# Adding the squares of six layer norms on VectorE, one chunk behind the value sums, instead of on GpSimd

### What is the reference?

```python
def gated_post_norm(z, y, mm, slot, g, b):
    return layer_norm(DEEPNORM_ALPHA * z + mm[:, 3 * slot + 2] * y, g, b)
```

### What does the change do?

GpSimd no longer adds squares. VectorE does it inside `sum_z`, after the value sum of chunk c, for the squares of chunk c - 1. At the first split chunk, group 0, the chunk before is added over all 512 tokens; group 1 of that chunk adds nothing. TensorE and ScalarE keep their code, their order and their waits.

```diff
-            def add_squares(m):
-
-                for c, w in z_order(m):
-                    if 0 < c < KC - 1:
-                        cols = slice(0, T if m < 4 else SEQ) if w is None else slice(w * SEQ, (w + 1) * SEQ)
-                        g0 = w or 0
-                        pool.wait_ge(s["sq_ready"], SQ_AT[m, c, g0])
-                        if c > 1:
-                            pool.wait_ge(s["s2_added"], S2_AT[m, c, g0] - 1)
-                        g.tensor_tensor(sum2[:, cols], sum2[:, cols], sq[:, c % 2, cols],
-                                        ALU.add).then_inc(s["s2_added"], 1)
...
-            add_squares(0)
...
@@ sum_z, behind the add to sum1 @@
+                if c == SPLIT_FROM[m] and ws[0] == 0:
+                    add_squares(m, c - 1, 0, slice(0, T))
+                elif c > 1 and c != SPLIT_FROM[m]:
+                    add_squares(m, c - 1, ws[0], cols)
+
+            def add_squares(m, c, w, cols):
+
+                dve.wait_ge(s["sq_ready"], SQ_AT[m, c, w])
+                if c > 1:
+                    dve.wait_ge(s["s2_added"], S2_AT[m, c, w] - 1)
+                V.tensor_tensor(sum2[:, cols], sum2[:, cols], sq[:, c % 2, cols], ALU.add).then_inc(s["s2_added"], 1)
```

More of the change, by code:

```diff
@@ L775, in _ @@
             pool.dma_start(bound[:], bound_d).then_inc(s["gla_in"], 16)
-            add_squares(1)
-            add_squares(2)
             pool.wait_ge(s["ada_turned"], turned_before(5))
             pool.dma_start(rope[:], rope_d[:, 0:2 * SEQ]).then_inc(s["odd_in"], 16)
-            add_squares(3)
-            add_squares(4)
-            add_squares(5)
         @block.scalar
```

### What does the profiler show before the change?

One profiled execution on the slowest core, in us unless ns is written; L12 is line 12 of the kernel. 1 busy time (PEld: TensorE's weight loads), 2 busy tenths in 40 slices (PEclk: granted clock), 3 DMA queues, 4 the chain that ended last, 5 costly groups with the idle time before them and its releaser, 6 DMA issues. The chain is left out here.

```text
span 1702.5 us, 23528 instructions
## 1 busy us (share of the span) xinstructions
PE 1669.5 (98%) x9103; PEld 1405.4 (83%) x9103; DVE 1178.6 (69%) x1852; ACT 708.6 (42%) x1157; POOL 71.1 (4%) x59
## 2 busy tenths in 40 slices
PE   7999999999999999999999999999999999999997
PEld 4788888889887889888888898888888888888886
DVE  5577958887576876778633376879466787776767
ACT  4543232224645436422222247322322267665453
POOL 1000000001000020000000020000000110100001
PEclk8999999999999999999999999999999999989998
DMA  9665546632321231655332233554466342245653
GB/s 316 240 210 173 161 152 230 205 94 86 101 78 59 69 135 50 203 181 165 119 99 86 84 128 133 191 177 151 159 219 198 92 148 75 75 140 168 207 167 110
DMA packets 86853, 248.37 MB, mean 146 GB/s; under 512 B 8836, under 2 KB 24869, under 8 KB 86742
## 3 DMA queue, kind: packets, MB, share of 16 engines
q1 hardware_dynamic: 86360, 245.98, 44.0%
q0 software_dynamic: 160, 0.46, 0.1%
q10 hardware_dynamic: 222, 0.43, 0.1%
HBM read 245.79 MB, written 1.05 MB: 145 GB/s over the span
## 5 line engine op out<-in xcount | busy, mean ns | idle before, releaser
L1257 DVE TENSOR_TENSOR w_lo<-raw,w_hi 128x1024 fp32r<-128x1024 f32 (+1 forms) x338 | 381.7, 1129 | 158.8 <-ACT w_hi L817 152.0
L2066 PE MATMUL bank<-a_both,w_hi 128*128 128x512 f32 (+1 forms) x1200 | 462.7, 386 | 0.8 <-DVE tmp_b L1510 0.5
L2067 PE MATMUL bank<-a_both,w_lo 128*128 128x512 f32 (+1 forms) x1200 | 460.8, 384 | 0.0
L2068 PE MATMUL bank<-a_both,w_hi 128*128 128x512 f32 (+1 forms) x1200 | 460.7, 384 | 0.0
L817 ACT CAST w_hi<-raw 128x1024 fp32r<-128x1024 f32 (+1 forms) x338 | 320.6, 955 | 160.4 <-DMA raw<-in_dram 149.8
L2066 PEld LDWEIGHTS bank<-a_both,w_hi 128*128 128x128 f32 x1200 | 225.8, 188 | 46.5 <-DVE mix L1837 1.2
L2068 PEld LDWEIGHTS bank<-a_both,w_hi 128*128 128x128 f32 x1200 | 225.9, 188 | 44.6
L2067 PEld LDWEIGHTS bank<-a_both,w_lo 128*128 128x128 f32 x1200 | 226.0, 188 | 44.2
L1275 DVE SCALAR_TENSOR_TENSOR acc<-ada,scol,acc 128x1024 f32<-128x1024 f32 x189 | 234.9, 1279 | 5.7 <-DMA ada<-in_dram 3.5
L2066 PE MATMUL bank<-h_both,w_hi 128*128 128x512 f32 (+1 forms) x473 | 183.6, 388 | 0.3 <-DVE w_lo L1257 0.3
L2068 PE MATMUL bank<-h_both,w_hi 128*128 128x512 f32 (+1 forms) x473 | 182.9, 387 | 0.0
(11 more groups left out here) (334 smaller groups left out, 2250.1 us busy)
## 6 DMA issues: line engine op xcount, KB each, us to landing
raw<-in_dram SPq DMA_DIRECT2D x229, 512.0 KB, 3.7
ada<-in_dram SPq DMA_DIRECT2D x120, 512.0 KB, 4.0
raw<-in_dram SPq DMA_DIRECT2D x64, 384.0 KB, 3.1
raw<-in_dram SPq DMA_DIRECT2D x64, 320.0 KB, 2.9
first<-in_dram SPq DMA_DIRECT2D x32, 256.0 KB, 7.0
first<-in_dram SPq DMA_DIRECT2D x8, 512.0 KB, 8.5
hz<-in_dram SPq DMA_DIRECT2D x4, 512.0 KB, 7.6
out_dram<-hz SPq DMA_DIRECT2D x8, 128.0 KB, 1.7
```

What stands on the lines that cost most here:

```text
L1257: V.tensor_tensor(lo_of(n)[:, 0:cols], raw[:, n % RING, 0:cols], hi_of(n)[:, 0:cols].bitcast(F32), ALU.subtract).then_inc(s["lo_ready"], 1)
L2066: pe.matmul(dst, w_at(0), x_at(0), start=first, stop=False, skip_group_check=shared)
L2067: pe.matmul(dst, w_at(1), x_at(0), start=False, stop=False, skip_group_check=shared)
L2068: return pe.matmul(dst, w_at(0), x_at(1), start=False, stop=last, skip_group_check=shared)
```

### How fast was the old version?

| | |
|---|---|
| three runs | 1703.91, 1703.57, 1702.48 us; median 1703.57 us |
| the profiled execution | 1704.33 us, of which span 1702.5 us |
| mean granted TensorE clock | 0.989 |
| TensorE matmuls | 98% of the span, 9103 instructions |
| VectorE | 69%, 1852 instructions |
| ScalarE | 42%, 1157 instructions |
| GpSimd | 4%, 59 instructions |

### What happened to the run time?

Change in run time: +0.16%.

| | before | after |
|---|---|---|
| median of 22 runs each | 1702.84 us | 1704.65 us |
| ratio, 95% interval | | 1.0016 (1.0009 to 1.0023) |
| span of the profiled execution | 1702.5 us | 1701.5 us |
| VectorE instructions | 1852 | 1893 |
| GpSimd instructions | 59 | 18 |

The changed kernel is slower by 0.16%, which is 2.7 us of 1702.84 (1.5 to 3.9 us). That ratio is not the one of the two medians in the table, which are 1.8 us apart. The forecast's difference, 3.8 us, stands just inside the interval. Its time, 1707.4 us, is 2.8 us too high, and the measured 1704.65 us lies at the lower edge of its range, 1704.6 us.

The account below looks back on a forecast made before the run. TensorE's matmuls fill 98% of the span, so VectorE matters only where TensorE waits. Terms 0.81 + 0.81 + 0.6 + 0.46 + 0.1 + 0.68 + 0.34 = 3.8 us on 1703.57 gave 1707.4 us, range 1704.6 to 1710.8 us.

Parts of the forecast that it names:

- Norms 4 and 5: Chains at these norms' ends: chunk 6's add (0.34 us) and L2138 (0.47 us) come in unhidden, +0.81 us each.
- C: Step in norms 4 and 5 from chunk 7's gated add to the last square sum; +0.81 us each was forecast.
- Chunk 7 of norm 4: VectorE's longer rounds in norm 4 were to stay hidden by 0.2 us, so chunk 7 starts no later.
- D: Step in norms 4 and 5 from chunk 7's gated add to the spread; 5.21 and 5.20 us before.
- Norm 1: VectorE is behind: 2.8 us of adds in, 2.6 us of hold-ups out; +0.68 us in group 0, +0.34 in group 1.
- Norms 0, 2 and 3, group 0: The square sum is ready later, so L2138 starts later: +0.2 us each, +0.6 us in all.
- A: Step from TensorE's first matmul of the last chunks to group 0's last square sum.
- What is removed: GpSimd's 41 adds go; VectorE's relief, at worst 1.1 us per add, was to pay only in norm 1.
- Rival 2: Stalls of norms 0, 2 and 3 close; norms 4, 5 and part of norm 1 remain: 2.3 us, 1705.9 us, chance 0.22.
- Group 1: Second group of norms 0, 2 and 3: L2138 later by 0.46 us in norm 3, 0.05 us each in norms 0 and 2.
- A fall of the clock: TensorE's granted clock dropping to 0.50 after waits, as in norm 1, group 1: 1.7 us each; no change was forecast.
- Rival 1: One or two more clock falls beside the sums, +1.7 to 3.4 us: 1709 to 1711 us, chance 0.17.

Follow-up runs that it names:

- swap: The changed kernel with TensorE's value sum matmuls put before the square sum's; ratio to the kernel before 1.0003 (0.9991 to 1.0016).
- after2: A repeat of the changed kernel with no edit, profiled again to test the clock; no time of its own is given.
- after3: Another repeat of the changed kernel with no edit, profiled again to test the clock; no time of its own is given.
- noadd: The changed kernel with no engine adding the squares of chunks 1 to 6, as the floor; no time given, 10.16 to 10.17 us for A in norms 0, 2, 3.
- best: VectorE adds squares up to chunk 5 in norms 0, 2 and 3 only, GpSimd the rest; ratio to the kernel before 1.0003 (0.9994 to 1.0011).
- before2: A repeat of the kernel before with no edit, profiled again to test the clock; no time of its own is given.

### Why was the prediction right?

**Norms 4 and 5.** +0.81 us each was forecast for C, and 0.78 and 0.77 us measured; swap splits it into 0.33 us for the add and 0.44 us for L2138, where the sum had 0.34 and 0.47 us. Chunk 7 of norm 4 was hidden, with 0.27 us of VectorE's idle time left, where the sum had 0.2 us. One part was missing: D grew by 0.77 to 1.19 us in the three profiles of after, 1.9 us for both norms together on average, and not by 1.55 us. Both kernels have a stretch at a granted clock of 0.50 behind these sums. In norm 4 it began at 1493.8 us in before, when the last square sum's matmuls (1493.39) were mostly done. In after it began at 1491.6, with the same matmuls (1491.47) only just started: they took 0.88 us, where they took 0.60 us before. In norm 4 of after2 and after3 that stretch began only about 5 us behind chunk 7's gated add, and D grew by 0.77 us, as C did.

**Norm 1.** Forecast +0.68 and +0.34 us, measured +0.61 and +0.36 us. Chunk 7's value sum came 0.13 us later, as forecast (9.77 us behind the first matmul of the last chunks, 9.64 before), so the balance of 2.8 us in against 2.6 us out held; noadd shows that the part that goes out was worth nothing by itself.

**Norms 0, 2 and 3, group 0.** Here a term failed. The forecast was +0.2 us each; A is unchanged, 10.36 us. The wait is there: after stands 0.2 us over the floor of 10.16 us. But so does before, for another reason. The step that failed was "What is removed", which gave the relief from GpSimd a worth only in norm 1. It did pay there, against the adds that came in. But it was also worth 0.2 us in each of norms 0, 2 and 3, where TensorE had been waiting for a weight split in the last chunks. That relief pays the new wait back, three times: 0.6 us of the 3.8. Rival 2 had nearly the right place, but the stalls don't close, they are balanced. The forecast also counted 0.12 us for a weight load between the answer and the first matmul; in norm 1 of after, L2131 starts 0.05 us after the add's end (631.22 + 0.42, 631.69).

**Group 1.** Norm 3 +0.46 forecast, +0.35 measured; norms 0 and 2 +0.05, and +0.02 measured.

**The total.** With the measured steps the sum is 3.3 us and not 3.8; the times say 2.7 us (1.5 to 3.9). The ratio, 1.0016, is on the near side of the 0.2% bound, where the forecast's sum stood on the far side: of its two chances, 0.56 and 0.42, the smaller one came. Nor do the times tell the forecast from rival 2, whose 2.3 us are in the interval as well; only the steps do. The absolute time was off by 2.8 us, of which 0.7 us are the base: the median of three runs, 1703.57 us, became 1702.84 us with 22. That 1704.65 us is inside the range at all, by 0.05 us, is luck.

A fall of the clock was priced at 1.7 us and costs 1.3 us in norm 1. Whether the change alters how often it comes was taken as no, and stays open. Rival 1's new falls in norms 0, 2 and 3 came in no profile.

Two things stay open. Between the steps' 3.3 us and the 2.7 us of the times there may be nothing, as the interval holds both, or the rarer fall in norm 1. And a stage whose code the change doesn't touch has two paces, 3 us apart (below). The faster one was seen only in the kernel before, in two of three profiles. That is as much as the whole effect, so the part of the times that it makes isn't known.

### What carries over to other kernels?

When a sum moves to a faster engine, look at where its **last** term lands in that engine's order, and not at the total: most of the 41 adds here cost nothing, and the two at the end of the bare chains cost over half of the loss, because the slow engine had run beside the chain of waits and the fast one is part of it. A consumer that waits for several sums should take first the one that is ready first. Here that is an exchange of two blocks of code. And before calling the relief of one engine from another worthless, look for gaps in the matmul pace behind a weight split, even when no wait is listed there.

### What did the runs show of the hardware?

The 0.2 us that TensorE lost at 395.50 to 395.94 stand in no list of waits of this profile. The differences of starts show them, and a kernel that leaves the adds out prices them.

The same kernel ran its last feed-forward at two paces. From chunk 7 of norm 4 to chunk 7 of norm 5, the kernel before took 197.0 us in its first profile and 194.0 and 194.1 us in the repeats, at a granted clock of 1.00 for nearly all of it: 795 and 810 matmuls between 1530 and 1670. All other kernels' profiles here, the changed one's three among them, had the slower pace. Among them are best and noadd, whose steps in norm 4 are those of before, so the adds in norm 4 can't be the whole reason. Whether it is chance wasn't settled. The first row is of before, the second of before2:

```profile
1530.00:1670.00 140.00, 140.00 (x795) 121.48 (x794) 98.21 (x151) 76.38 (x135) 1.39 (x1) 1.00 0.58 180
```
```profile
1530.00:1670.00 140.00, 140.00 (x810) 122.43 (x809) 100.93 (x154) 78.21 (x138) 2.79 (x2) 1.00 0.59 182
```
